# Final norms of the last rows shared among VectorE, ScalarE and GpSimd

**Profiler page.** The page is one execution under the profiler, slowest core; times in us unless marked ns, Lnnn a source line. Parts: engine busy times, 40 slices in busy tenths (PEclk is TensorE's granted clock), DMA queues, the critical chain, the costliest instruction groups (busy, mean ns, idle before and its releaser), DMA issues. The chain is left out here.

```text
span 1929.0 us, 31574 instructions
## 1 busy us (share of the span) xinstructions
PE 1840.9 (95%) x11506; PEld 1643.3 (85%) x11506; DVE 1460.2 (76%) x2278; ACT 1052.6 (55%) x1526; POOL 316.4 (16%) x335
## 2 busy tenths in 40 slices
PE   6999999998999999988979999999999999999995
PEld 6888878887689978767959999999999999999994
DVE  4444788999776578898767777777878777787886
ACT  4334337886851532487335556555555655555564
POOL 1000002223940100136010121110011111001110
PEclk9999999999999999999979999999999999999998
DMA  6323230000141523201356777777777777777886
GB/s 212 104 99 126 94 114 1 1 1 23 34 164 56 219 77 97 89 1 67 131 217 212 262 265 261 248 227 249 249 262 265 261 246 231 248 248 265 310 272 235
DMA packets 62756, 325.14 MB, mean 169 GB/s; under 512 B 8336, under 2 KB 14608, under 8 KB 32464
## 3 DMA queue, kind: packets, MB, share of 16 engines
q1 hardware_dynamic: 46640, 265.55, 38.8%
q0 software_dynamic: 16032, 58.47, 10.4%
HBM read 287.55 MB, written 34.87 MB: 167 GB/s over the span
## 5 line engine op out<-in xcount | busy, mean ns | idle before, releaser
L2621 PE MATMUL psum<-xT,whi 128*128 128x384 f32 x1024 | 294.8, 360 | 1.4 <-DVE xT L2119 1.4
L2621 PE MATMUL psum<-xT,whi_x 128*128 128x384 f32 x1024 | 293.7, 359 | 0.0
L2048 DVE TENSOR_TENSOR wlo_x<-wraw_x,whi_x 128x2048 fp32r<-128x2048 f32 x96 | 218.4, 2287 | 59.0 <-ACT whi_x L1326 58.9
L2622 PE MATMUL psum<-xT,wlo 128*128 128x192 f32 x1024 | 257.0, 251 | 0.0
L2622 PE MATMUL psum<-xT,wlo_x 128*128 128x192 f32 x1024 | 256.5, 250 | 0.0
L2142 PE MATMUL psum<-ht_hi,whi 128*128 128x512 f32 (+1 forms) x624 | 238.1, 382 | 11.0 <-DVE ht_lo L1410 6.9
L2143 PE MATMUL psum<-ht_lo,whi 128*128 128x512 f32 (+1 forms) x624 | 235.7, 378 | 0.0
L2144 PE MATMUL psum<-ht_hi,wlo 128*128 128x512 f32 (+1 forms) x624 | 235.6, 378 | 0.0
L2048 DVE TENSOR_TENSOR wlo<-wraw,whi 128x2048 fp32r<-128x2048 f32 x94 | 213.4, 2283 | 17.8 <-ACT whi L1326 17.8
L2622 PEld LDWEIGHTS psum<-xT,wlo 128*128 128x128 f32 x1024 | 196.5, 192 | 0.6
L2622 PEld LDWEIGHTS psum<-xT,wlo_x 128*128 128x128 f32 x1024 | 195.7, 191 | 0.0
(11 more groups left out here) (402 smaller groups left out, 4180.3 us busy)
## 6 DMA issues: line engine op xcount, KB each, us to landing
wraw<-moe_chunks SPq DMA_DIRECT2D x96, 1024.0 KB, 6.1
wraw_x<-moe_chunks SPq DMA_DIRECT2D x96, 1024.0 KB, 6.8
wraw<-w_in_chunks SPq DMA_DIRECT2D x36, 1024.0 KB, 5.0
wraw<-w_out_chunks SPq DMA_DIRECT2D x8, 1024.0 KB, 5.6
xin<-x POOLq DMA_DIRECT2D x12, 512.0 KB, 5.8
acc_scratch<-x POOLq DMA_DIRECT2D x12, 512.0 KB, 3.4
h_scratch<-h POOLq DMA_DIRECT2D x12, 512.0 KB, 4.3
fin<-acc_scratch SPq DMA_DIRECT2D x11, 512.0 KB, 10.9
```

Source lines behind the costliest of these rows:

```text
L2048: tt(moe_lo[i % 4], moe_raw[i % 4].rearrange("p (k n) -> p k n", k=KT), moe_hi[i % 4].bitcast(F32), ALU.subtract).then_inc(w_lo_done, 1)
L2621: mm(bank[:, 0:2 * TOK], hi[:, k, cols], xT[:, k, :], start=(k == 0), stop=False)
L2622: last = mm(bank[:, 0:TOK], lo[:, k, cols], xT[:, k, 0:TOK], start=False, stop=(k == KT - 1))
```

**Starting point.**

| what | value |
| --- | --- |
| time, median of 3 | 1924.56 us (1924.18 to 1929.99) |
| span of the profiled execution | 1929.0 us |
| PE busy | 1840.9 us (95%) |
| DVE busy | 1460.2 us (76%) |
| ACT busy | 1052.6 us (55%) |
| POOL busy | 316.4 us (16%) |

**Reference program.**

```python
def rmsnorm(x, g):
    xf = x.astype(jnp.float32)
    y = xf * lax.rsqrt(jnp.mean(xf * xf, axis=-1, keepdims=True) + RMS_EPS)
    return (y * g.astype(jnp.float32)).astype(x.dtype)

def expert_choice_ffn(x, w_router, w_gate, w_up, w_down):
    ...
    ye = jnp.einsum('ecf,efd->ecd', hid, w_down) * gate[..., None].astype(x.dtype)
    out = jnp.zeros_like(xf).at[idx.reshape(-1)].add(ye.reshape(-1, d))
    return out.reshape(b, s, d)

def trunk(x):
    ...
    x = x + expert_choice_ffn(h, w_router[l], w_gate[l], w_up[l], w_down[l])
    return rmsnorm(x, final_g)
```

**Change tried.** GpSimd multiplies nine tiles by the weights in place, after their squares are taken: `fix_p`, tiles 4, 5, 6, 7, 8 and 11, and the first halves of `xe_s` and `xe_p`. For `fix_p` and tiles 4 to 8 VectorE then scales by the root with a plain multiplication by a scalar in place of the combined instruction. ScalarE scales tile 11 and the first halves of `xe_s` and `xe_p`; VectorE does the second halves with the combined instruction. The square of tile 6 moves into the group of the roots of 4 and 5, and the squares of 9 to 11 move ahead of ScalarE's copy of the first half of the down projection. The scatter of `fix_p` stands behind four of GpSimd's multiplications.

```diff
--- before.py
+++ after.py
@@ -314,7 +314,7 @@
         rows_added = sem("rows_added")
         y_in = [sem(f"y_in{i}") for i in range(6)]
         fss, fms, frms, fy, y_out = sem("fss"), sem("fms"), sem("frms"), sem("fy"), sem("y_out")
-        fix_in, fixed, fix_out = sem("fix_in"), sem("fixed"), sem("fix_out")
+        fix_in, gained, fix_out = sem("fix_in"), sem("gained"), sem("fix_out")
         end_in, end_s, end_p, end_done, end_out = (sem("end_in"), sem("end_s"), sem("end_p"), sem("end_done"),
                                                    sem("end_out"))
         half_added, adds_done, scattered = sem("half_added"), sem("adds_done"), sem("scattered")
@@ -427,7 +427,8 @@
                 return fin[:, n % 7, :]
             return moe_raw[0][:, 0:D]
 
-        norm_order = ((0, 1, 2, 3), (12, 4, 5), (6, 7, 8), (9, 10, 11), (13, 14, 15, 16))
+        norm_order = ((0, 1, 2, 3), (12, 4, 5, 6), (7, 8), (9, 10, 11), (13, 14, 15, 16))
+        gained_order = (12, 4, 5, 6, 7, 8, 11, 13, 14)
 
         def squared(n):
 
@@ -599,7 +600,10 @@
 
             def store_final(n):
 
-                sp.wait_ge(fy, n + 1)
+                if n == NT - 1:
+                    sp.wait_ge(frms, 5)
+                else:
+                    sp.wait_ge(fy, n + 1)
                 sp.dma_start(y[final_rows(n), :], final_tile(n)).then_inc(y_out, 16)
 
             with sp.Fori(0, LATE) as e:
@@ -894,15 +898,24 @@
             pool.indirect_dma_start(out=xe_p[:, :], out_offset=None, in_=acc_dram, in_offset=rows_at(ti_p)
                                     ).then_inc(end_in, 16)
 
-            pool.wait_ge(y_out, 16 * 4)
-            pool.wait_ge(fixed, 1)
-            pool.indirect_dma_start(out=y, in_=fix_p[:, :], in_offset=None, out_offset=rows_at(fi_p)
-                                    ).then_inc(fix_out, 16)
+            pool.wait_ge(gain_in, 16 * 4)
+            for n in gained_order:
+                if n == 7:
+                    pool.wait_ge(y_out, 16 * 4)
+                    pool.wait_ge(end_done, 1)
+                    pool.indirect_dma_start(out=y, in_=fix_p[:, :], in_offset=None, out_offset=rows_at(fi_p)
+                                            ).then_inc(fix_out, 16)
+                pool.wait_ge(fss, squared(n))
+                a = (fix_p[:, :] if n == 12 else xe_s[:, 0:BLK] if n == 13 else xe_p[0:64, 0:BLK] if n == 14
+                     else final_tile(n))
+                pool.tensor_tensor(a, a, gain[0:a.shape[0], 0:a.shape[1]], ALU.mult).then_inc(gained, 1)
             pool.wait_ge(y_out, 16 * NT)
-            pool.wait_ge(end_done, 1)
+            pool.wait_ge(end_done, 2)
+            pool.wait_ge(frms, 8)
             pool.indirect_dma_start(out=y, in_=xe_p[:, :], in_offset=None, out_offset=rows_at(ti_p)
                                     ).then_inc(end_out, 16)
-            pool.wait_ge(end_done, 2)
+            pool.wait_ge(end_done, 3)
+            pool.wait_ge(frms, 9)
             pool.indirect_dma_start(out=y, in_=xe_s[:, :], in_offset=None, out_offset=rows_at(gi_s)
                                     ).then_inc(end_out, 16)
 
@@ -1296,6 +1309,12 @@
                     act.wait_ge(fss, squared(n) - 1)
                 act.activation(junk[0:src.shape[0], 0:src.shape[1]], src, ACT.Square, accum_out=out).then_inc(fss, 1)
 
+            def scaled(n, tile, a, root):
+
+                act.wait_ge(fms, n)
+                act.wait_ge(gained, gained_order.index(tile) + 1)
+                act.activation(a, a, ACT.Copy, scale=root).then_inc(frms, 1)
+
             def roots(n, src, out):
                 act.wait_ge(fms, n)
                 act.activation(out, src, ACT.Sqrt).then_inc(frms, 1)
@@ -1308,12 +1327,15 @@
                 if (e, j) == (LATE, 9):
                     roots(1, small[:, 1, 0:4], small[:, 2, 0:4])
                 if (e, j) == (LATE + 1, 9):
+                    final_square(6)
                     act.wait_ge(fms, 2)
                     act.activation(small[0:64, 6, 1:2], small[0:64, 5, 1:2], ACT.Sqrt)
-                    roots(2, small[:, 1, 4:6], small[:, 2, 4:6])
-                    for n in (6, 7, 8):
+                    roots(2, small[:, 1, 4:7], small[:, 2, 4:7])
+                    for n in (7, 8):
                         final_square(n)
-                    roots(3, small[:, 1, 6:9], small[:, 2, 6:9])
+                    roots(3, small[:, 1, 7:9], small[:, 2, 7:9])
+                    for n in (9, 10, 11):
+                        final_square(n)
 
             def expert(e, last, unrolled=True):
                 act.activation(mark2[0:1, 15:16], mark2[0:1, 0:1], ACT.Silu)
@@ -1345,16 +1367,17 @@
                         act.wait_ge(tile_done, e * TILES + 2 + 16 + (2 if half == 0 else 3))
                         act.activation(tp[:, half, :], down_banks(half)[1][64:P, :], ACT.Copy).then_inc(tp_done, 1)
                         if half == 0:
-                            for n in (9, 10, 11):
-                                final_square(n)
                             roots(4, small[:, 1, 9:NT], small[:, 2, 9:NT])
                             final_square(13)
                             final_square(14)
+                            scaled(5, 11, final_tile(NT - 1), small[:, 3, NT - 1:NT])
                         else:
                             final_square(15)
-                            roots(5, small[0:64, 5, 5:6], small[0:64, 6, 5:6])
+                            roots(6, small[0:64, 5, 5:6], small[0:64, 6, 5:6])
                             final_square(16)
-                            roots(6, small[:, 5, 3:4], small[:, 6, 3:4])
+                            roots(8, small[:, 5, 3:4], small[:, 6, 3:4])
+                            scaled(7, 14, xe_p[0:64, 0:BLK], small[0:64, 7, 5:6])
+                            scaled(9, 13, xe_s[:, 0:BLK], small[:, 7, 3:4])
                     elif j in (9, 11):
                         half = (j - 9) // 2
                         bank_s, bank_p = down_banks(half)
@@ -1979,6 +2002,9 @@
 
             def final_norm(t):
 
+                if t in gained_order:
+                    dve.wait_ge(gained, gained_order.index(t) + 1)
+                    return ts(final_tile(t), final_tile(t), small[:, 3, t:t + 1], None, ALU.mult).then_inc(fy, 1)
                 stt(out=final_tile(t), in0=final_tile(t), scalar=small[:, 3, t:t + 1], in1=gain[:, :],
                     op0=ALU.mult, op1=ALU.mult).then_inc(fy, 1)
 
@@ -1993,18 +2019,19 @@
                     for t in ((0,), (1, 2), (3,))[j - 9]:
                         final_norm(t)
                 if (e, j) == (LATE + 1, 9):
-                    dve.wait_ge(fss, squared(5))
+                    dve.wait_ge(fss, squared(6))
                     ts(small[0:64, 5, 1:2], small[0:64, 4, 1:2], 1.0 / D, EPS, ALU.mult, ALU.add)
-                    mean_squares(4, 6)
+                    mean_squares(4, 7)
                     dve.wait_ge(frms, 2)
                     own.step(dve.reciprocal(small[0:64, 7, 1:2], small[0:64, 6, 1:2]))
-                    roots_in(2, 4, 6)
-                    stt(out=fix_p[:, :], in0=fix_p[:, :], scalar=small[0:64, 7, 1:2],
-                        in1=gain[0:64, :], op0=ALU.mult, op1=ALU.mult).then_inc(fixed, 1)
+                    roots_in(2, 4, 7)
+                    dve.wait_ge(gained, 1)
+                    ts(fix_p[:, :], fix_p[:, :], small[0:64, 7, 1:2], None, ALU.mult).then_inc(end_done, 1)
                     final_norm(4)
                     final_norm(5)
                     dve.wait_ge(fss, squared(8))
-                    mean_squares(6, 9)
+                    mean_squares(7, 9)
+                    final_norm(6)
 
             def end_half(e, half, i):
 
@@ -2076,16 +2103,17 @@
                     if j in (9, 11) and last:
                         half = (j - 9) // 2
                         if half == 0:
-                            roots_in(3, 6, 9)
-                            final_norm(6)
+                            roots_in(3, 7, 9)
+                            final_norm(7)
                             end_half(e, 0, 0)
-                            end_half(e, 0, 1)
-                            final_norm(7)
                             dve.wait_ge(fss, squared(11))
                             mean_squares(9, NT)
+                            end_half(e, 0, 1)
                             final_norm(8)
-                            roots_in(4, 9, NT)
-                            for n in range(9, NT):
+                            dve.wait_ge(frms, 4)
+                            dve.reciprocal(small[:, 3, 9:NT], small[:, 2, 9:NT]).then_inc(fms, 1)
+                            dve.wait_ge(fms, 5)
+                            for n in range(9, NT - 1):
                                 final_norm(n)
                             dve.wait_ge(fss, squared(14))
                             own.step(ts(small[:, 5, 2:3], small[:, 4, 2:3], 1.0 / D, EPS, ALU.mult, ALU.add))
@@ -2099,10 +2127,12 @@
```

(10 more changed lines are left out.)

**Forecast.** VectorE's fixed order was taken to bound the tail; 4.4 us saved, less some 2 us for tile 7, a few tenths for a copy and about 0.2, gave 1924.6 - 1.7 = 1922.9, rounded to 1923 us, range 1919.5 to 1926.5.

**Outcome.** Run time stayed within half a per cent, up by 0.36%.

The change made the kernel slower: 1934.61 us, median of 12 runs (1931.81 to 1938.89), against 1927.66 us for the kernel before, median of 12 runs (1924.18 to 1932.35). The ratio is 1.0036, with a 95% interval from 1.0025 to 1.0047; the medians differ by 6.95 us. The profiled span is 1933.3 us.

What follows compares the result with a forecast made beforehand.

Steps and rivals of the forecast that it cites:

- the tail is bound by VectorE's order: After TensorE ends at 1907.4 us, VectorE's fixed order was said to bound the span's end, to 1929.0 us.
- 4.4 us are taken from VectorE: On VectorE, six norms become scalings, 3.2 us, and tile 11 leaves it, another 1.3 us.
- The second join: VectorE's joining of the last rows near the end, forecast to begin near 1910.7 us instead of 1912.6.
- The wait for tile 7: GpSimd's multiplication of tile 7 stands behind the scatter of fix_p, so VectorE idles some 2 us.
- The net gain of 1.7 us: At the end of the kernel, GpSimd's scatter of xe_p was to go out about 1.7 us earlier.
- some tenths for a copy that moves: VectorE's added wait for the copy now behind the squares of tiles 9 to 11: a few tenths of a us.
- The way to a slower kernel: GpSimd and VectorE hinder each other, a multiplication takes 4.8 us, scatter 5 us late, time about 1930 us; chance 0.04.
- The level: The starting time of the whole kernel before the change, taken as 1924.6 us, from which the gain was subtracted.

**Why the prediction was wrong.**

The main cause of the measured outcome is that in this kernel's tail VectorE's splits, norms and scalings of tiles do not run at the same time as GpSimd's multiplications: where the two meet, one stands until the other is through, and VectorE bounds the tail. The nine multiplications alone, added to the unchanged kernel on spare tiles with nobody waiting for them, cost 0.46% (0.29 to 0.63%); the change as a whole measured 0.36% slower (0.25 to 0.47%); and the changed kernel with the multiplications cut to one element, all else kept, was back at the time of before (ratio 0.9996, interval 0.9983 to 1.001). In the unchanged kernel with the multiplications added, VectorE's instructions lasted 8.54 us longer in all, which is the whole growth of the end of the kernel (8.6 us).

Below, a split is VectorE's subtraction that makes the low part of a chunk of weights, a scaling is the plain multiplication of a tile by the root, a combined norm the instruction with root and weights that it replaces, and the stretch runs from VectorE's last split but one to GpSimd's last scatter.

- That the tail is bound by VectorE's order, and not by TensorE: right. TensorE's last product starts at 1905.59 in the changed kernel, and VectorE joins the last expert's second half to its rows only at 1917.36.
- "4.4 us are taken from VectorE", from a price of 0.75 us for a scaling and 1.28 us for a combined norm: this is the step that failed. The prices were read where GpSimd was idle, and the two engines' times were treated as independent. Beside GpSimd's multiplications a scaling took up to 5.07 us, a split of 2.29 us took 4.37, and three columns of statistics took 2.29 instead of 0.15; the five scalings of whole tiles had a mean of 1.81 us, more than the 1.28 us of the instruction that they replaced. The second join, forecast 1.9 us earlier, came 8.2 us later when counted from the start of the stretch.
- The wait for tile 7, put at some 2 us: it is there, with 2.57 us, but it costs little by itself. With multiplications of the same sizes on spare tiles, so that nobody waited for products, VectorE stood inside the scaling instead of in front of it, until the same three multiplications had passed: 6.17 us, against 2.57 and 5.07 us with the change, where each multiplication is about 0.5 us longer.
- The net gain of 1.7 us in the rest (4.4 us less the wait for tile 7 and some tenths for a copy that moves): not shown term by term. With the multiplications cut to one element the stretch fell from 26.9 to 24.85 us, but the wait for tile 7 was then 0.34 us and not 2, so by the prediction's terms over 3 us should have come free. VectorE instead stood idle for 1.30 us, waiting for ScalarE's squares of tiles 9 to 11, and for 0.52 us, waiting for the copy behind them, where the prediction had a few tenths; and at the end the scatters waited for the store of tile 11. That 2.05 us lies near 1.7 is luck. In the measured times, 2 us cannot be told from nothing.
- The way to a slower kernel was named (the two engines hinder each other, a time of about 1930 us), but only as a lengthening of GpSimd's multiplications to 4.8 us, and at 4 in 100. The multiplications of tiles 7, 8 and 11, from which it was worked out, kept to 2.33 to 2.40 us; those that met a split, of tiles 5 and 6, took 3.99 and 4.44. What lengthened the chain was VectorE's own time, and that from the splits onward, before the first norm of the stretch. The profile of before gave GpSimd's price, 2.4 us a tile, and with it a warning: seven of the nine multiplications start in a stretch in which VectorE has little idle time.
- The level: 1924.56 us was the median of three runs. Twelve runs gave 1927.66 us and a spread of 8 us, so the range, which ended at 1926.5, was too narrow at its upper end even for the kernel before.

The account by the runs, for the stretch: 26.9 us before; 24.85 us with the change's order and scalings but no products; 31.2 us with multiplications of 1.9 us on spare tiles in place of the change's; 34.6 us with the change itself, whose multiplications take 2.4 us; 35.5 us with multiplications of 1.9 us on spare tiles added to the kernel before, whose norms are the longer, combined ones.

A better place for GpSimd's multiplications, where VectorE is idle, was not tried.

**What to carry to other kernels.**

In this kernel, work moved from VectorE to GpSimd on tiles in SBUF was not taken off VectorE's chain: price such work as time that both engines share, and count it as a gain only where it falls into VectorE's idle time. A duration read where the other engine was idle need not hold beside it; look in the trace for an instruction that has two lengths (0.75 and 5.07 us) and at what runs on GpSimd during the longer one. A cheap test is to add the new work alone, on spare tiles and without waits, to the kernel that is already there.

**What the runs showed of the hardware.**

- A scaling on VectorE can wait not only for the GpSimd multiplication that is running but for a whole row of them: with the change one was running when the scaling began and another went ahead of it (5.07 us in place of 0.75), and with multiplications on spare tiles three went ahead (6.17 us), though there its recorded start, 1900.86, lies 0.02 us ahead of the first of the three. It ended 0.56 us behind the last multiplication in both. The combined norms, with two tiles as inputs, mostly took turns with GpSimd; but once two of them in a row, of 1.27 us each, went ahead of a multiplication, which lasted 4.70 us in place of 1.89. The Trainium skill, page SBUF — State Buffer, section Who interferes with whom, has the lock held for one whole instruction and issue order decide; these instructions went ahead of one with an earlier recorded start, which that rule alone does not give.
- Size does not protect: an instruction on 128x3 statistics stood for 2.29 us behind GpSimd, while one on a 64x1 column right before it took 0.14 us; it started as the split ended, and why it passed is not shown. On the other side, a one-element GpSimd instruction of 0.18 us took 1.26 us beside a split.
- Not every VectorE instruction stands. With the multiplications added to the kernel before, a reciprocal of 128x3 statistics at 1900.85 took 0.18 us, as before, in the middle of a multiplication (1900.52 to 1902.41). In the changed kernel two reductions that read PSUM, at 1879.08 and 1880.43, took 0.55 and 0.56 us beside GpSimd's first multiplication (1878.55 to 1881.42), their usual length.
- A GpSimd multiplication of 128x1024 took 1.88 to 1.90 us where both inputs were the same tile and 2.33 to 2.41 us where they were two tiles, with VectorE idle or standing.
